# Handing 512 row norms to all partitions: a trip through DRAM against a transposition in squares of 32 and sixteen small copies

## The diff under test

The norm of row 128 s + p is now computed in partition p, column s (`rstd_col` itself; before, the rows were loaded four to a partition). VectorE transposes squares of 32 x 32, each of whose columns is the same norm column broadcast 32 times, into the scratch `sum1`; after that, every partition of quadrant q holds, for each s, the 32 norms of that quadrant. Sixteen copies of 32 partitions x 128 elements bring each quadrant's norms to all four quadrants: eight on VectorE (target quadrants 0 and 1), eight on ScalarE (2 and 3). The two loads from DRAM, the store to it and their waits are gone. The load of step 4's x and weights moves ahead of the last block of rows, and the last square and the mean move behind the split of step 4.

```diff
-            by_four = x.rearrange("t (q s) d -> (t q) s d", s=TT)
             def load_x_rows(s):
-                sp.dma_start(x_rows[:, s * D:(s + 1) * D], by_four[:, s, :]).then_inc(x_rows_loaded[s], 16)
+                sp.dma_start(x_rows[:, s * D:(s + 1) * D], x[s]).then_inc(x_rows_loaded[s], 16)
...
+            load_x(4)
+            load_v(4)
             load_x_rows(3)
-            for i in (4, 5, 6):
+            for i in (5, 6):
...
+        def turned_part(q):
+            return sum1[q * QUADRANT:(q + 1) * QUADRANT, 0:P].rearrange("p (s t) -> p s t", s=TT)
+        def rstd_part(to, q):
+            return rstd_rows[to * QUADRANT:(to + 1) * QUADRANT, :].rearrange(
+                "p (s q t) -> p s q t", s=TT, q=QUADRANTS)[:, :, q, :]
...
 # ScalarE
-            square_of(3)
             x_hi_of(4)
             w_hi_of(4)
+            square_of(3)
             for i in range(2, V_STEPS):
-                if i == 3:
-                    act.wait_ge(rstd_ready, 1)
-                    act.dma_start(rstd_dram.rearrange("(p s) -> p s", s=TT),
-                                  rstd_by_four[:, :]).then_inc(rstd_sent, 16)
+                if i == 2:
+                    act.wait_ge(rstd_turned, 1)
+                    for to in (2, 3):
+                        for q in range(QUADRANTS):
+                            act.activation(rstd_part(to, q), turned_part(q), ACT.Copy).then_inc(rstd_spread, 1)
...
-                if i == 3:
-                    act.wait_ge(rstd_sent, 16)
-                    act.dma_start(rstd_rows[:, :],
-                                  rstd_dram.partition_broadcast(P)).then_inc(rstd_spread, 16)
-                    act.dma_start(rstd_col[:, :], rstd_dram.rearrange("(s p) -> p s", p=P),
-                                  allow_slow_non_contiguous=True).then_inc(rstd_col_loaded, 16)
...
                         if i == V_STEPS - 1:
-                            act.wait_ge(rstd_col_loaded, 16)
...
 # VectorE
-                    dve.wait_ge(rstd_spread, 16)
+                    dve.wait_ge(rstd_spread, QUADRANTS * QUADRANTS)
...
+            x_lo_of(4)
+            w_lo_of(4)
             dve.wait_ge(squared, TT)
             dve.tensor_scalar(ms_col[:, :], ss_col[:, :], 1.0 / D, EPS, ALU.mult,
                               ALU.add).then_inc(ms_ready, 1)
-            x_lo_of(4)
-            w_lo_of(4)
+            dve.wait_ge(rstd_ready, 1)
+            dve.transpose(sum1[:, 0:P].rearrange("p (s t) -> p s t", s=TT),
+                          rstd_col[:, :].unsqueeze(2).to_broadcast([P, TT, QUADRANT])).then_inc(rstd_turned, 1)
+            dve.wait_ge(rstd_turned, 1)
+            for to in (0, 1):
+                for q in range(QUADRANTS):
+                    dve.tensor_copy(rstd_part(to, q), turned_part(q)).then_inc(rstd_spread, 1)
...
 # GpSimd
-            pool.tensor_tensor(rstd_by_four[:, :], ms_col[:, :], neg_half[:, 0:1].to_broadcast([P, TT]),
+            pool.tensor_tensor(rstd_col[:, :], ms_col[:, :], neg_half[:, 0:1].to_broadcast([P, TT]),
                                ALU.pow).then_inc(rstd_ready, 1)
```

More of the change, by code:

```diff
@@ L73 @@
 OUT_SLOTS = 4
+QUADRANT = 32
+QUADRANTS = P // QUADRANT
 def step_of(u, p):
@@ L112, in sem @@
             return ctx.enter_context(nc.semaphore(name))
-        rstd_dram = nc.dram_tensor("rstd_dram", (SEQ,), F32, kind="Internal").ap()
         with ExitStack() as early:
@@ L135, in hybrid_layer @@
         rstd_col = sb("rstd_col", [P, TT])
-        rstd_by_four = sb("rstd_by_four", [P, TT])
         ss_col = sb("ss_col", [P, TT])
@@ L234, in hybrid_layer @@
         rstd_ready = sem("rstd_ready")
-        rstd_sent = sem("rstd_sent")
+        rstd_turned = sem("rstd_turned")
         rstd_spread = sem("rstd_spread")
-        rstd_col_loaded = sem("rstd_col_loaded")
         hn_done = sem("hn_done")
```

## The computation

```python
D_MODEL, SEQ, EPS = 2048, 512, 1e-6      # batch 1, depth 1, float32; D_IN = 6 * 1024

def _rmsnorm(x, gain):
    x32 = x.astype(jnp.float32)
    y = x32 * lax.rsqrt(jnp.mean(x32 * x32, axis=-1, keepdims=True) + EPS)
    return (y * gain.astype(jnp.float32)).astype(x.dtype)

hn = _rmsnorm(x, pre_norm_gain)                        # 512 rows, one norm for each
q, k, v, g_a, u_b, g_b = split(einsum('bsd,de->bse', hn, w_in))
y_a = stick_breaking_attention(q, k, v) * silu(g_a)    # 8 heads x 128
y_b = multiscale_pool(u_b) * silu(g_b)                 # 4 groups x 256
out = x + _rmsnorm(concat(y_a, y_b) @ w_out, post_norm_gain)
```

## Baseline

| what | us |
|---|---|
| median of the runs | 754.19 |
| the profiled execution, its own time | 756.16 |
| its span | 754.4 |
| TensorE busy | 736.1 (98%) |
| VectorE busy | 481.5 (64%) |
| ScalarE busy | 389.9 (52%) |
| norms: the power on GpSimd (L1212, starts at 28.15) | 1.02 |
| norms to DRAM (L533, issued at 29.84), to landing | 6.0 |
| norms from DRAM to all partitions (L541, issued at 35.84), to landing | 6.7 |
| norms from DRAM into a column (L543, issued at 36.19), to landing | 8.9 |
| ScalarE copy of 128 x 256 (L567), and the start of the next instruction after its own | 0.37, and 0.27 later |
| VectorE subtraction of 128 x 256 (L942), likewise | 0.41, and 0.33 later |

### Profiler output for the unedited kernel

The page is one execution under the profiler, slowest core; times in us unless marked ns, Lnnn a source line. Parts: engine busy times, 40 slices in busy tenths (PEclk is TensorE's granted clock), DMA queues, the critical chain, the costliest instruction groups (busy, mean ns, idle before and its releaser), DMA issues.

```text
span 754.4 us, 11839 instructions
## 1 busy us (share of the span) xinstructions
PE 736.1 (98%) x4912; PEld 679.6 (90%) x4912; DVE 481.5 (64%) x572; ACT 389.9 (52%) x530; POOL 62.4 (8%) x85
## 2 busy tenths in 40 slices
PE   7999989999999999999999999999999999999996
PEld 5778879999999999999999999999998888888884
DVE  3379976767677767875786966776688532142333
ACT  4645466646656646665655566655569332132200
POOL 0000000110020110011100021020010000000000
PEclk9999999999999999999999999999999999999999
DMA  8944435666645756666555566556645613152242
GB/s 316 368 151 126 141 81 147 166 164 188 165 116 164 194 144 171 154 163 168 162 146 158 168 165 172 151 121 180 175 150 214 223 41 132 51 168 90 78 140 111
DMA packets 37060, 118.48 MB, mean 157 GB/s; under 512 B 4752, under 2 KB 5776, under 8 KB 36368
## 3 DMA queue, kind: packets, MB, share of 16 engines
q1 hardware_dynamic: 30288, 96.49, 37.1%
q0 software_dynamic: 5760, 20.97, 16.7%
q10 hardware_dynamic: 960, 0.27, 0.2%
HBM read 113.52 MB, written 4.20 MB: 156 GB/s over the span
## 4 chain that ended last, share of the span: by engine, by line
PE 83%; DVE 7%; DMA 4%; issue 3%; ACT 2%; SPq 1%; DVEq 0%; POOLq 0%; POOL 0%; ACTq 0%
PE ps L1257 27%; PE ps L1258 27%; PE ps L1259 27%; DMA mix<-xT 2%; PE ps L1348 1%; DVE mix L848 1%; DVE raw_lo L813 1%; PE ps L1346 1%; DMA rstd_rows<-rstd_dram 1%; DVE a_lo L881 1%; DVE a_lo L878 1%; DMA rstd_dram<-rstd_by_four 1%; ACT w_hi L470 1%; SPq L367 1%; DVE sum L853 0%
## 5 line engine op out<-in xcount | busy, mean ns | idle before, releaser
L1257 PE MATMUL ps<-a_hi,w_hi 128*128 128x256 f32 x1120 | 318.2, 284 | 3.5 <-ACT p_neg L571 1.3
L1258 PE MATMUL ps<-a_lo,w_hi 128*128 128x256 f32 x1120 | 316.9, 283 | 0.0
L1259 PE MATMUL ps<-a_hi,raw_lo 128*128 128x256 f32 x1120 | 316.8, 283 | 0.0
L813 DVE TENSOR_TENSOR raw_lo<-raw,w_hi 128x1024 fp32r<-128x1024 f32 x155 | 189.3, 1223 | 58.7 <-ACT w_hi L470 58.0
L1257 PEld LDWEIGHTS ps<-a_hi,w_hi 128*128 128x128 f32 x1120 | 214.8, 192 | 4.6 <-issue 3.0
L1258 PEld LDWEIGHTS ps<-a_lo,w_hi 128*128 128x128 f32 x1120 | 214.8, 192 | 0.4
L1259 PEld LDWEIGHTS ps<-a_hi,raw_lo 128*128 128x128 f32 x1120 | 214.8, 192 | 0.0
L470 ACT ACTIVATE w_hi<-raw 128x1024 fp32r<-128x1024 f32 x155 | 163.5, 1055 | 75.7 <-PE ps L1259 71.5
L1257 PE MATMUL ps<-a_hi 128*128 128x512 f32 x192 | 74.9, 390 | 0.0
L1258 PE MATMUL ps<-a_lo,a_hi 128*128 128x512 f32 x192 | 74.8, 390 | 0.0
L1259 PE MATMUL ps<-a_hi,a_lo 128*128 128x512 f32 x192 | 74.7, 389 | 0.0
(11 more groups left out here) (135 smaller groups left out, 869.1 us busy)
## 6 DMA issues: line engine op xcount, KB each, us to landing
raw<-w_heads SPq DMA_DIRECT2D x100, 512.0 KB, 4.2
raw<-w_heads POOLq DMA_DIRECT2D x40, 512.0 KB, 6.4
raw<-w_out SPq DMA_DIRECT2D x32, 512.0 KB, 4.9
raw<-w_v SPq DMA_DIRECT2D x15, 512.0 KB, 11.7
mix<-xT SPq DMA_DIRECT2D x16, 256.0 KB, 10.5
x_rows<-x SPq DMA_DIRECT2D x4, 1024.0 KB, 13.3
raw<-x SPq DMA_DIRECT2D x8, 512.0 KB, 4.4
out<-mix SPq DMA_DIRECT2D x6, 512.0 KB, 2.7
```

Of the source, the lines that this page charges most:

```text
L813: dve.tensor_tensor(raw_slot(raw_lo, slot), raw_slot(raw, slot), hi_slot(g).bitcast(F32), ALU.subtract).then_inc(w_split, 1)
L1257: pe.matmul(dst, sta[0], mov[0], start=first, stop=False, skip_group_check=True)
L1258: pe.matmul(dst, sta[0], mov[1], start=False, stop=False, skip_group_check=True)
L1259: return pe.matmul(dst, sta[1], mov[0], start=False, stop=last, skip_group_check=True)
```

## Forecast, written ahead of the run

TensorE was taken as the bound (98% busy). Early waits of 5.96 us less a new 0.9 allowed 5.1, the chain 3.9; less half a microsecond, 3.4 us gained: 750.8 us, range 749.3 to 753.4.

## Timing with the edit

The kernel needs nearly the same time, 0.19% less.

| | before | after |
|---|---|---|
| median of 18 runs, us | 754.05 (753.08 to 757.17) | 752.52 (751.76 to 754.37) |
| ratio after to before, 95% interval | | 0.9981 (0.9975 to 0.9987) |
| the profiled execution, its own time | 756.16 | 751.76 |
| its span | 754.4 | 750.0 |
| TensorE busy | 736.1 (98%) | 733.9 (98%) |

The kernel is 1.5 us faster (0.19%), inside the predicted range but less than half of the 3.4 us forecast. The two profiles alone would say 4.4 us.

The account below looks back on a forecast made before the run.

Parts of the forecast that it names:

- the chain: Last four early TensorE waits follow VectorE's first normalization, late through DRAM; all later splits queue behind it; moves 3.9 us forward.
- the new start: VectorE's first normalization, after the splits of steps 5 and 6, was to start at about 38.7 us.
- the last square, put at 28.0 us: ScalarE's last square, begun at 25.86 before, was to begin at 28.0 with 0.75 MB loaded ahead of its rows.
- the transposition, put at an end of 31.9: After mean and power, done at 31.4 us, the transposition of the norms was to end at 31.9.
- The copies were put at 0.16 to 0.2 us: Each 128-column copy, eight per engine, priced from the 256-column rows; both engines free at 33.4 us.
- The half microsecond taken off for semaphore delays: Deduction from the 3.9 us that the chain allows, leaving a forecast gain of 3.4 us.
- TensorE was to wait 0.9 us before values step 5: Step 5, due at 35.9 us, was to get its operands at about 36.8: a new wait of 0.9 us.
- normalization starts at 38.7 us instead of 42.61: VectorE's first normalization moves 3.9 us earlier, a shift seen at the product of 112.97 and kept to the end.

## Review

### Why the prediction fell short

**What set the time.** The kernel is 1.5 us faster (752.52 against 754.05 us) because VectorE gets the norms sooner and starts to normalize sooner. In eight profiles, of five different kernels, the fourth product behind the values stage started 70.33 to 70.38 us after the first normalization, whatever lay before it; with the spreading changed alone the kernel took 751.57 and, timed again, 752.50 us against 754.47 and 754.11 us, and with the order of loads and squares changed alone it took 754.14 against 754.47 us (ratio 0.9999). So the transposition with its copies, in place of the trip through DRAM, is the cause, and the order adds nothing that these runs resolve.

**Right: the chain.** The prediction said that all later splits queue behind the first normalization and that its shift stays to the end. With the norms left out of the way altogether, normalization started at 35.91 us and the kernel took 749.92 us (ratio 0.9938); only there was TensorE free of waits before the first products.

**Right as a sum, by two errors that cancel: the new start.** Forecast 38.7 us; three profiles of the new arrangement gave 38.63, 38.25 and 38.94. In the first of them the last square, put at 28.0 us, began at 27.03, and the transposition, put at an end of 31.9, ended at 30.68. The copies were put at 0.16 to 0.2 us and took 1.95 / 8 = 0.24 us on VectorE and 2.63 / 8 = 0.33 us on ScalarE, where rows of 256 columns had stood 0.33 and 0.27 us apart: scaling those with the length went too low. The half microsecond taken off for semaphore delays came from no row, and the start shows none beyond what the 38.7 holds. TensorE was to wait 0.9 us before values step 5 and waited 1.32, 0.65 and 0.77 us in those three profiles.

The transposition took 0.31 us for 128 x 128 of float32, where 0.5 us had been left for it. The Trainium skill, "VectorE: DVE Perf Modes", section "The three transpose paths", has 311 ns for that shape in bf16 and says that VectorE transposes blocks of 32 x 32 only; the trace shows the same time for float32, and the sixteen copies are there because of the blocks.

**Wrong: the size of the term "normalization starts at 38.7 us instead of 42.61", a shift of 3.9 us.** The start that was subtracted from, 42.61, came from one execution that took 756.16 us, 2.1 us more than the median of the same program. A second profile of that program, of an execution that took 754.46 us, had the start at 41.19 us and 4.88 us of waits instead of 5.96. The trip through DRAM varies: 12.8 us from the issue of the store to the first normalization in the one, 11.9 us in the other, and 10.1 us in the kernel with only the order changed; the store was also issued 0.5 us earlier in the second profile (29.32 against 29.84 us). An estimate for the median execution, worked out from the times: 754.05, less 1.76 us (a profiled execution's time less its span), less 711.6 us, gives a start near 40.7 us. Against 38.7 that is a gain of 2.0 us, not 3.9. The forecast took a gain over the slow execution off the median: the same 3.4 us taken off that execution's own 756.16 us would have given 752.8 us, close to the 752.52 measured. The warning stood in the numbers at hand: the profiled execution's time beside the median.

The Trainium skill, "DMA: Bandwidth & Descriptors", section "Latency and other measured facts", puts the access latency of HBM at 0.2 us on average and 2 us at high load. Here the 2 KB store took 6.0 us from issue to landing (29.84 to 35.84 us), while the DMA engines were 9 tenths busy with the values' loads. That is three times the higher figure, and no run here splits it or shows how much of it is that latency.

**The last half microsecond.** From 2.0 us to the measured 1.5 there is no single proof. Two things can make it up. First, the starts after the change may be early ones, as 42.61 was a late one: both profiled executions of the kernel after were faster than the medians of their runs, 751.76 against 752.52 us (the lowest of its 18 runs) and 751.86 against 752.79 us. The same estimate for its median execution, 752.52 less 1.76 less 711.6 us, gives a start near 39.2 us, not 38.7. Second, TensorE can wait again later on for an operand of a head. It did so for 1.15 us near 196 us in the profile with the removed tile put back, where a load of weights had landed late, and for 0.2 us between 400 and 450 us in one of two profiles of the kernel after. The two profiles with the spreading changed alone and the three with the trip through DRAM show no such wait. Which of the two it is, and whether the earlier TensorE meets such loads more often, stays open.

**What the forecast did not see.** The change also removed a small tile (128 x 4, which held the norms on their way to DRAM), and everything allocated behind it moved by 16 bytes for each partition; the matmuls of the values stage became faster, 388 to 394 ns against 395, a step of 24 of them 5.50 us against 5.63. With the tile's place kept they were at 395 ns again, and the kernel took 752.80 us beside 752.79 us without: a faster TensorE only waited longer for the same chain. This is also why TensorE's waits fell by just 2.26 us between two profiles whose spans differ by 4.4.

### What to carry to other kernels

Before subtracting from a start time in a profile, set the profiled execution's own time beside the median: if it is 2 us off, a forecast of 3 us rests on one execution's luck, and most of all where the term is a DMA among busy queues. Find the one event whose distance to the end is constant (here the first normalization, 711.4 to 711.9 us before the end in seven of nine profiles; 713.3 where a load came late, 712.7 with the norms left out) and price a change by how far it moves that event. Handing 512 norms to all partitions through DRAM amid heavy loads cost 10 to 13 us; a transposition and sixteen copies cost 3 (30.37 to 33.34 us). ScalarE's half of the copies is the longer one by 0.67 us, and VectorE then waits for ScalarE; moving a copy or two from ScalarE to VectorE was not tried.

### What the hardware showed that was not expected

- Moving tiles by 16 bytes for each partition changed the pace of matmuls by 2%: 24 matmuls of 128 x 512 took 5.50 us in the kernel after (37.06 to 97.58 us, 11 steps) and 5.61 us with the 128 x 4 tile put back in front of them (37.37 to 99.05 us, 11 steps), at a granted clock of 1.00 in both. In the order in which the kernel allocates its tiles, the split x, the stationary operand (128 x 128), lies behind that tile and the split weights, the moving operand (128 x 512), in front of it. So, if addresses follow that order, it is the stationary operand that moved. Other places were not tried.
- Copies of 32 partitions, 128 elements long, most of them to another quadrant, cost 0.24 us on VectorE and 0.33 us on ScalarE, back to back.
- The transfers of the norms (2 KB to DRAM, then 256 KB to all partitions), in the same program, took 6.0 + 6.7 us in one execution and 5.9 + 5.9 us in another; with only the order of loads and squares changed, 5.2 + 4.8 us.
